# Spreading the gate vectors of a two-layer block earlier, and folding weight and scale into one vector

### What is the reference?

```python
for layer in range(DEPTH):
    shift_m, scale_m, gate_m, shift_f, scale_f, gate_f = adaln(c, ada_w[layer], ada_b[layer])
    h = rmsnorm(x, norm_mix[layer]) * (1.0 + scale_m) + shift_m
    ...
    mix = even_mixer(h, ...) if layer % 2 == 0 else odd_mixer(h, ...)
    x = x + gate_m * mix
    h = rmsnorm(x, norm_ffn[layer]) * (1.0 + scale_f) + shift_f
    x = x + gate_f * grouped_moe(h, ...)
return rmsnorm(x, final_norm)
```

### What does the change do?

The spread of a gate and its copy leave the residual. For the gate after a mixer, the spread moves to the end of the turn ahead of the projection, and the copy to the start of the projection; for the gate after a MoE, the spread moves into the router behind the counting of groups, and the copy to the end of ScalarE's part in the router. The banks are 6 and 7 in place of 4 and 5. TensorE's wait for the copy moves from the next norm to the gather at the start of the MoE. In the norm ahead of the router, weight times (1 + scale) is made once, into the weight's buffer, in place of one multiplication by (1 + scale) for each token tile.

```diff
+        def gate_after(s):
+            return next(r for r in range(s, len(STAGES)) if STAGES[r][0] == "residual")
...
 # TensorE, turn
                     last.then_inc(turned, 1)
+                if s and by_columns(s - 1):
+                    spread_vector(GAIN0[gate_after(s)], 6).then_inc(spread_pe, 1)
...
 # TensorE, norm
                 if m is not None:
-                    if k_gate(s):
-                        pe.wait_ge(gate_copied, k_gate(s))
                     if by_columns(s):
...
 # TensorE, residual
-                if kind == "gate":
-                    spread_vector(GAIN0[s], 4).then_inc(spread_pe, 1)
...
 # TensorE, router
                 count_groups(k)
+                spread_vector(GAIN0[gate_after(s)], 6).then_inc(spread_pe, 1)
...
 # TensorE, moe
+                pe.wait_ge(gate_copied, k_gate(s) + 1)
                 gather(k, 0)
...
 # ScalarE, project
                 act.wait_ge(ada_out, 16 * {"attn": 3, "mlstm": 9}.get(name, 12))
+                if name in ("even", "odd"):
+                    copy_gate(gate_after(s))
...
 # ScalarE, residual
-                else:
-                    act.wait_ge(spread_pe, SPREAD0[s] + 1)
-                    act.activation(gain[GAIN0[s] % GAINBUFS][:, :], psum[:, 4:6, :].rearrange("p b w -> p (b w)"),
-                                   ACT.Copy).then_inc(gate_copied, 1)
+
+            def copy_gate(s):
+
+                act.wait_ge(spread_pe, SPREAD0[s] + 1)
+                act.activation(gain[GAIN0[s] % GAINBUFS][:, :], psum[:, 6:8, :].rearrange("p b w -> p (b w)"),
+                               ACT.Copy).then_inc(gate_copied, 1)
...
 # ScalarE, router
                 link(act.activation(stat[:, 7:8], const[:, C_EPS:C_EPS + 1], ACT.Silu))
+                copy_gate(gate_after(s))
...
 # VectorE, norm
+                if m is not None:
+                    weight = gain[g % GAINBUFS][:, :]
+                    dve.wait_ge(spread_pe, SPREAD0[s] + 1)
+                    link(dve.scalar_tensor_tensor(out=weight, in0=scale, scalar=1.0, in1=weight, op0=ALU.add, op1=ALU.mult))
                 for t in range(TT):
...
                         link(ins)
-                        dve.wait_ge(spread_pe, SPREAD0[s] + 1)
-                        link(dve.scalar_tensor_tensor(out=nrm[:, t, :], in0=scale, scalar=1.0,
-                                                      in1=nrm[:, t, :], op0=ALU.add, op1=ALU.mult))
                         mark(tt(nrm[:, t, :], nrm[:, t, :], shift, ALU.add), normed, done)
```

### Where does the old version spend its time?

One profiled execution on the slowest core, in us unless ns is written; L12 is line 12 of the kernel. 1 busy time (PEld: TensorE's weight loads), 2 busy tenths in 40 slices (PEclk: granted clock), 3 DMA queues, 4 the chain that ended last, 5 costly groups with the idle time before them and its releaser, 6 DMA issues.

```text
span 2274.6 us, 31344 instructions
## 1 busy us (share of the span) xinstructions
PE 2099.5 (92%) x13218; PEld 1831.1 (81%) x13218; DVE 1351.5 (59%) x1302; ACT 1132.9 (50%) x1455; POOL 440.9 (19%) x305
## 2 busy tenths in 40 slices
PE   6999978999899899799999877999998986999997
PEld 6898967999899798699988666777777875877775
DVE  5777436556665674755653656666665247665765
ACT  4765445565566454556543435544443244454543
POOL 2683000375166200036610000000000000000000
PEclk9999988999999899899999988999998787999999
DMA  9897523787688564368755105878886204688874
GB/s 321 291 311 234 170 70 130 238 278 258 199 290 292 152 168 147 111 228 292 264 175 158 56 19 195 311 283 318 329 307 204 92 1 151 244 315 310 326 292 175
DMA packets 224348, 494.95 MB, mean 218 GB/s; under 512 B 11848, under 2 KB 167608, under 8 KB 199472
## 3 DMA queue, kind: packets, MB, share of 16 engines
q1 hardware_dynamic: 200608, 410.20, 52.6%
q0 software_dynamic: 23328, 81.71, 10.6%
q10 hardware_dynamic: 272, 1.05, 0.1%
HBM read 485.53 MB, written 12.10 MB: 219 GB/s over the span
## 4 chain that ended last, share of the span: by engine, by line
PE 85%; DVE 8%; ACT 3%; DMA 2%; issue 2%; DVEq 0%; SPq 0%; ACTq 0%
PE psum L997 82%; DVE nrm L2071 2%; PE psum L1063 1%; DMA ring<-in_ffn_w_up 1%; DMA ring<-in_ffn_w_gate 1%; ACT wh L1687 1%; PE psum L1598 1%; DVE low L2071 1%; PE psum L1242 1%; DVE wide L2071 0%; DVE xl L2071 0%; DVE nrm L2165 0%; DVE nrm L2191 0%; ACT wide L1978 0%; DVE aux L2071 0%
## 5 line engine op out<-in xcount | busy, mean ns | idle before, releaser
L2071 DVE TENSOR_TENSOR low<-ring,wh 128x2048 fp32r<-128x2048 f32 (+2 forms) x338 | 812.3, 2419 | 522.7 <-ACT wh L1687 520.4
L1687 ACT ACTIVATE wh<-ring 128x2048 fp32r<-128x2048 f32 (+2 forms) x338 | 640.6, 1903 | 433.5 <-PE psum L997 242.9
L997 PE MATMUL psum<-xh,wh 128*128 128x256 f32 x1832 | 523.9, 286 | 14.1 <-DVE low L2071 7.3
L997 PE MATMUL psum<-xl,wh 128*128 128x256 f32 x1832 | 522.9, 285 | 0.0
L997 PE MATMUL psum<-xh,low 128*128 128x256 f32 x1832 | 520.3, 284 | 0.0
L997 PEld LDWEIGHTS psum<-xh,wh 128*128 128x128 f32 x1832 | 355.1, 194 | 19.8 <-issue 12.3
L997 PEld LDWEIGHTS psum<-xl,wh 128*128 128x128 f32 x1832 | 353.3, 193 | 1.5
L997 PEld LDWEIGHTS psum<-xh,low 128*128 128x128 f32 x1832 | 353.4, 193 | 0.0
L769 POOL TENSOR_TENSOR big<-big 128x1024 f32<-128x1024 f32 x144 | 300.2, 2085 | 245.7 <-ACT big L1783 237.6
L997 PE MATMUL psum<-wh,xh 128*128 128x256 f32 (+5 forms) x864 | 276.2, 320 | 4.0 <-DVE xl L2071 3.9
L997 PE MATMUL psum<-wh,xl 128*128 128x256 f32 (+5 forms) x864 | 276.0, 319 | 0.0
(11 more groups left out here) (350 smaller groups left out, 2391.9 us busy)
## 6 DMA issues: line engine op xcount, KB each, us to landing
ring<-in_moe_w_gate SPq DMA_DIRECT2D x64, 1024.0 KB, 5.2
ring<-in_moe_w_up SPq DMA_DIRECT2D x64, 1024.0 KB, 5.8
ring<-in_moe_w_down SPq DMA_DIRECT2D x64, 1024.0 KB, 5.2
big<-in_ada_w POOLq DMA_DIRECT2D x48, 1024.0 KB, 6.7
ring<-in_ffn_w_gate SPq DMA_DIRECT2D x44, 1024.0 KB, 6.0
ring<-in_ffn_w_up SPq DMA_DIRECT2D x44, 1024.0 KB, 5.8
ring<-in_ffn_w_down SPq DMA_DIRECT2D x44, 1024.0 KB, 5.1
ring<-in_mlstm_w_in SPq DMA_DIRECT2D x16, 1024.0 KB, 5.6
```

The costliest lines, as they stand in the source:

```text
L997: return pe.matmul(out_, lhsT, rhs, start=start, stop=stop, **kw)
L1687: act.activation(wh[n % PARTS][:, 0:w], ring[SLOT_OF[n]][:, 0:w], ACT.Copy).then_inc(high, 1)
L2071: return dve.tensor_tensor(out_, a, b, op)
```

### What were the times without the change?

| what | value |
|---|---|
| time, median of 3 runs | 2274.84 us (2271.24 to 2276.3) |
| span of the profiled execution | 2274.6 us |
| TensorE busy (PE) | 2099.5 us, 92% |
| VectorE busy (DVE) | 1351.5 us, 59% |
| ScalarE busy (ACT) | 1132.9 us, 50% |
| chain that ended last | PE 85%, DVE 8%, ACT 3%, DMA 2%, issue 2% |
| copies of a spread gate (ACT, line 1950) | 4, of 1.02 us |
| granted TensorE clock 1344.6 to 1356.4 us, and 1356.4 to 1366 us | 0.98, and 0.50 of full speed |

### What was expected?

TensorE runs dry after each output projection or MoE, and VectorE's residual and norm set the time. Removals of 17.2 us (5.4 for each of two mixers, 6.4 after MoEs), with 0.8 us added, gave 2258 us, range 2250 to 2265.

### Faster or slower?

Run time went down by 0.89%.

The changed kernel took 2255.34 us (median of 5 runs, 2252.95 to 2257.65) against 2274.84 us before: 19.5 us less, a ratio of 0.9911 with a 95% interval of 0.989 to 0.9931. The forecast was 2258 us.

What follows compares the result with a forecast made beforehand.

Steps and rivals of the forecast that it cites:

- The forecast of 5.4 us for each mixer: Residual after each of two mixers: 3.0 us gate wait goes, tile 0's two 1.22 us steps run under tile 1's products.
- The forecast of nothing for the single weight product: Norm ahead of the router: one 1.22 us product replaces two, but waits for scale and shift spread, so nothing counted.
- The 3.2 us for each MoE: Residual after a MoE: only the gate wait goes, about 3.2 us behind the last product; 6.4 us with the last residual.
- In the router the spread was expected to take 3.8 us at the lower clock: Router, 4.04 us gap before the gather: spread and copy 2.9 us; spread 3.8 us at lower clock, about half a microsecond late.
- The 0.8 us added for delays: Turn and router: both places run late by about half a microsecond at the lower clock; 0.8 us added in all.
- the one about the turn: Turn ahead of a projection: spread falls into a 3.23 us TensorE gap, at lower clock late by about half a microsecond.

### Why was the prediction right, and which of its steps missed?

The main cause is the wait for the gate at the four gated residuals. With the gate spread and copied ahead, VectorE starts on the stage's output as soon as a tile is ready. From the last product to the end of the norm, each mixer took 10.31 us in place of 15.63; after the first MoE the next projection started 2.83 us sooner behind the last product, and the end of the kernel came 3.14 us sooner behind the last product of the second MoE. That is 16.61 us of the 19.5 us measured. With the gates moved and the products by (1 + scale) left on each token tile, the kernel took 2258.68 us, and that distance was 10.46 us.

- The forecast of 5.4 us for each mixer (3.0 of waiting, 2.4 by taking tile 0 under the products of tile 1) held: 5.32 us. In the changed kernel with tile 0 held back until the last product of tile 1, VectorE's start moved from 2.81 us behind that product (the forecast read 3.0) to 0.10 us, which gives 2.71 us for the wait. Taken off 15.63 us this leaves 12.92 us, worked out and not run by itself; the kernel with tile 0 let go and the old products by (1 + scale) measured 10.46 us, a further 2.46.
- The forecast of nothing for the single weight product held within 0.15 us for each norm, and for the reason named: it has to wait for scale and shift, 1.02 us in the trace. The parts do not add up on their own, though: on the kernel before, the single product saved 1.26 us for each norm (15.63 to 14.37 us), and in the changed kernel holding tile 0 back cost only 1.35 us in place of 2.46. About 1.1 us is won by either and only once.
- The 3.2 us for each MoE were 2.83 and 3.14. After the first, VectorE's start did move by 3.13 us, from 3.01 us behind the last product to 0.12 ahead of its end, but it then idled 1.04 us for the columns of scale and shift where it had idled 0.73.
- In the router the spread was expected to take 3.8 us at the lower clock and to delay the gather by about half a microsecond. It took 3.76 us at a granted clock of 0.50, and the gather came 0.74 and 0.60 us later behind the router's first product (0.13 to 0.75 us in the two other traced kernels that spread the gate there). The 0.8 us added for delays does not fit its own working, since half a microsecond at two routers and two turns would be 2 us; the two routers alone cost 1.34 us.
- The step that failed is the one about the turn, the transposing ahead of a projection: that the gate's spread there, at the lower clock, would run late by half a microsecond. It took 1.88 us at a granted clock of 1.00, ended ahead of the odd projection with 1.78 us of the gap left, and cost nothing. It paid, instead: the odd projection's first 10.8 us ran at a granted clock of 1.00, 2.4 GHz, in place of 0.72, an average between that and 1.2 GHz. From that projection's start to the last product of its mixer the kernel took 4.19 us less. Adding the same amount of unread work to the gap of the kernel before gave 1.00 and 4.23 us as well, with the gates still in the residual. Two further traced kernels with the gate's spread in this gap ran at 1.00, one without it at 0.74, so at this projection the clock is shown to follow the work in the gap. The size is less firm: those two gained 3.06 and 3.12 us, as the clock of the 30 us behind the start was 0.83 in them and 0.89 in the other two with work in the gap, and the total with the unread work, 2275.77 us against 2277.5, does not resolve the gain. The Trainium skill, "TensorE: Matmul & The Clock Gate", section "What's actually happening", says of this clock that "the default state is throttled, and activity releases the throttle". The traces of this projection agree, 0.72 with an idle gap of 3.23 us ahead of it, 1.00 with work and 1.78 us, while ahead of the even projection the same spread left 0.84 as it was.

The sum by these parts is -16.61 + 1.34 - 4.19 = -19.46 us, beside 19.5 us between the medians; the forecast was 16.8. That the two agree to less than 0.1 us is chance, as the sum is of one execution each and the medians of several that scatter. The two profiled spans differ by 21.3 us. The other 1.9 us lie in stretches that the change hardly touches, and they vary between executions: over the six traces of this case the first mixer took 180.45 to 183.70 us and the second MoE 345.17 to 348.20 us. What makes them vary was not tested.

### What carries over to other kernels?

A vector that is known early should be ready early: where the critical engine starts a stage with a spread and a copy of it, their length goes once for each stage, and a second wait that hid behind the first (here for the second tile) goes with it. Count such savings in the order in which waits end, not one by one: here savings that were worth 1.26 and 2.46 us by themselves were worth 2.61 us together. Where TensorE has a gap ahead of dense products, small work that must be done anyway can go into it: at both projections 1.88 us of it cost nothing that the traces show, and at one of the two it saved 3.06 to 4.23 us by the clock of what follows.

### What did the hardware show that was not expected?

Work in a gap does not lift the clock everywhere. Ahead of the even projection the same spread of 1.88 us stood in the gap after the change, and the views by window of the first 10.7 us of that projection, before and after, show the same clock. Each is shown with the first product and one soon behind it:

```profile
1164.30:1175.00 10.70, 10.66 (x78) 10.70 (x79) 3.17 (x3) 4.75 (x4) 9.40 (x16) 0.84 0.69 222
```

```profile
1164.34 0.36 PE L997 MATMUL psum<-xh,wh 128*128 128x256 f32 x1 [4.12 <-DVE xl L2071]
...
1164.94 0.41 PE L997 MATMUL psum<-xl,wh 128*128 128x256 f32 x1
```

```profile
1163.50:1174.20 10.70, 10.63 (x77) 10.66 (x78) 3.14 (x3) 5.69 (x5) 9.37 (x16) 0.84 0.69 223
```

```profile
1163.57 0.36 PE L1001 MATMUL psum<-xh,wh 128*128 128x256 f32 x1 [2.40 <-DVE xl L2080]
...
1164.18 0.42 PE L1001 MATMUL psum<-xl,wh 128*128 128x256 f32 x1
```

There the gap was 4.12 us before and 2.40 us after, and in both the first products ran at the pace of the higher clock (0.28 us for the second) and fell to the lower one (0.41 and 0.42 us) soon behind the start. Why the odd projection kept its clock and the even one did not is left open. The spread itself shows both levels: the same four matmuls took 1.88 us in the turn, at a granted clock of 1.00 (2.4 GHz), and 3.76 us in the router, at 0.50 (1.2 GHz).
